# A transformer block's key and value projection as full 32-bit matmuls, its convolution taps all on VectorE, and its convolution projections ahead of the index queries

### Which function is being tuned?

```python
h = rmsnorm(x, norm_mix)                       # x: 2048 x 1024, float32
u = h @ w_in                                   # conv GLU | q | k | v | idx q | idx k | idx head weights | gates
# convolution branch
a, gt = u_conv[:, :512], u_conv[:, 512:]
c = causal_depthwise_conv(a * sigmoid(gt), conv_w, width=31) + conv_b
y_conv = silu(layernorm(c)) @ w_conv_out
# sparse attention branch
score = sum_h w_idx[h] * relu(q_idx[h] @ k_idx.T)      # 8 index heads, causal
keep the 256 highest-scoring keys of each query        # exact top-k
y_attn = softmax(q @ k.T / 8 - slope * distance)[kept] @ v @ w_attn_out   # 8 heads, one k and v
x = x + (sigmoid(g_A) * y_conv + sigmoid(g_B) * y_attn) @ w_out
x = x + (silu(hf @ w_gate) * (hf @ w_up)) @ w_down     # hf = rmsnorm(x)
out = rmsnorm(x)
```

### Which lines change?

The tokens are no longer split: the gain is multiplied into the key and value weights once (`KVW`), and TensorE multiplies 32-bit weights with 32-bit tokens as they arrive, in pieces of 256 columns in all but the first and last step of a group. The token buffer grows from 3 to 8 pairs. All four channel groups run their taps on VectorE; the diagonals go. The convolution's first four projections come ahead of the index queries. The values are turned by a transpose instead of a product with a stacked identity.

```diff
-    XR_PAIRS, DIAGONALS, BUILT_AHEAD = 3, 12, 8
+    NR, NS, XR_PAIRS = 5, 3, 8
...
-    DVE_TAPS = [(ch, k) for ch in range(0, KC, 2) for k in range(TAPS)]
+    DVE_TAPS = [(ch, k) for ch in range(KC) for k in range(TAPS)]
...
+    IN_ORDER = [("conv", n) for n in range(4)] + [("qi", n) for n in range(N_Q)] + [("conv", n) for n in range(4, N_CONV)]
...
             if g == 2:
-                ORDER += {0: [("qi", 0)], 1: [("qi", 1)], 3: [("qi", 2)], 4: [("qi", 3), ("wi", 0)], 6: [("conv", 0)], 7: [("wi_turn", 0), ("conv", 1)]}.get(k, [])
+                ORDER += {0: [("conv", 0)], 1: [("conv", 1)], 2: [("conv", 2)], 3: [("conv", 3)], 4: [("qi", 0)], 5: [("qi", 1)], 6: [("qi", 2)],
+                          7: [("qi", 3)]}[k] + some(dve_taps, 4 * int(k > 1))
...
             if g == GROUPS - 1:
-                ORDER += [("idx", u) for u in IDX_OF[0][2 * k:2 * k + 2]] + some(dve_taps, 2) + some(pe_taps, int(k > 4))
-                ORDER += {1: [("conv", 2)], 3: [("conv", 3)], 5: [("conv", 4)], 7: [("conv", 5)]}.get(k, [])
+                ORDER += [("idx", u) for u in IDX_OF[0][3 * k - 6:3 * k - 3] if k > 1] + some(dve_taps, 7)
+                ORDER += {0: [("wi", 0)], 1: [("wi_turn", 0)], 2: [("conv", 4)], 3: [("conv", 5)], 5: [("conv", 6)], 6: [("conv", 7)]}.get(k, [])
...
     for n, u in enumerate([u for gr in range(1, GROUPS) for u in IDX_OF[gr]]):
-        ORDER += BEFORE.get(n, []) + [("idx", u)] + some(dve_taps, 1 + n % 2) + some(pe_taps, 2)
+        ORDER += BEFORE.get(n, []) + [("idx", u)] + some(dve_taps, 2)
...
-            def x_round(n):
-                k = n % KD
-                dve.wait_ge(x_in[n // 2 % XR_PAIRS], 16 * (n // 2 // XR_PAIRS + 1))
-
-                if n >= 4:
-                    dve.wait_ge(kv_used, n - 3)
-                v.tensor_scalar(XS[:, n % 4, 0, :], XR[:, n % (2 * XR_PAIRS), :], vec[:, V_MIX + k:V_MIX + k + 1], None, ALU.mult).then_inc(x_hi, 1)
-
-            def x_rest(n):
-                k = n % KD
-                dve.wait_ge(x_hi, n + 1)
-                v.scalar_tensor_tensor(out=XS[:, n % 4, 1, :], in0=XR[:, n % (2 * XR_PAIRS), :], scalar=vec[:, V_MIX + k:V_MIX + k + 1],
-                                       in1=XS[:, n % 4, 0, :].bitcast(f32), op0=ALU.mult, op1=ALU.subtract).then_inc(x_lo, 1)
+            def weight_gains(c):
+
+                dve.wait_ge(w_in[c], 16)
+                for j in range(KD // N_KV):
+                    k = c * KD // N_KV + j
+                    ins = v.tensor_scalar(KVW[:, k, :], by_step(c)[:, j, :], vec[:, V_MIX + k:V_MIX + k + 1], None, ALU.mult)
+                ins.then_inc(kv_weighted, 1)
...
-                pe.wait_ge(x_lo, n + 1)
-                xh, xl = XS[:, n % 4, 0, :], XS[:, n % 4, 1, :]
-                o = PS[:, gr % 2, :]
-                mm(o, KVS[:, k, HI_K], xh, start=k == 0, stop=False)
-                mm(o, KVS[:, k, HI_K], xl, start=False, stop=False)
-                mm(o, KVS[:, k, LO_K], xh, start=False, stop=k == KD - 1)
-
-                o = PS[:, 2 + gr % 2, :]
-                both, vh = KVS[:, k, HI_V.start:LO_V.stop], KVS[:, k, HI_V]
-                if k == 0:
-                    mm(o, both, xh, start=True, stop=False)
-                ins = mm(o[0:DH, :], vh, xl, start=False, stop=False)
-                if k:
-                    ins = mm(o, both, xh, start=False, stop=k == KD - 1)
+                pe.wait_ge(x_in[n // 2 % XR_PAIRS], 16 * (n // 2 // XR_PAIRS + 1))
+                pieces = [slice(0, GT)] if k in (0, KD - 1) else [slice(0, GT // 2), slice(GT // 2, GT)]
+                for rows, bank, cols in ((P, gr % 2, COLS_K), (DH, 2 + gr % 2, COLS_V)):
+                    for piece in pieces:
+                        ins = mm(PS[0:rows, bank, piece], KVW[:, k, cols], XR[:, n % (2 * XR_PAIRS), piece], start=k == 0, stop=k == KD - 1)
                 ins.then_inc(kv_used, 1)
...
-                elif kind == "tap":
-                    ch, k = TAP_ITEMS[i]
-                    if k == 0:
-
-                        pe.wait_ge(kv_kept, GROUPS - 1)
-                        pe.wait_ge(glu_done, ch + 1)
-                    pe.wait_ge(diagonal_built, i + 1)
-                    mm(PS[:, TAP_BANK[ch], 0:OWN].rearrange("p (b n) -> p b n", b=2), DG[:, i % DIAGONALS, :],
-                       GLU[:, ch, :, HALO - TAPS + 1 + k:HALO - TAPS + 1 + k + P], start=k == 0, stop=k == TAPS - 1).then_inc(tap_pe, 1)
```

More of the change, by code:

```diff
@@ L29 @@
 KV_COLS = 3 * DH + HEADS
-HI_K, HI_W, HI_V, LO_V, LO_K, LO_W = (slice(0, P), slice(P, P + HEADS), slice(P + HEADS, KV_COLS), slice(KV_COLS, KV_COLS + DH),
-                                      slice(KV_COLS + DH, KV_COLS + DH + P), slice(KV_COLS + DH + P, 2 * KV_COLS))
+COLS_K, COLS_W, COLS_V = slice(0, P), slice(P, P + HEADS), slice(P + HEADS, KV_COLS)
 MASKED = -3.0e37
@@ L39 @@
 N_KV, N_CONV, N_Q = 2, 2 * KC, HEADS * DH // P
-C_QI = N_KV
-C_CONV = C_QI + N_Q
-C_Q = C_CONV + N_CONV
+C_IN = N_KV
+C_Q = C_IN + N_Q + N_CONV
 C_GB = C_Q + N_Q
@@ L66, in build_block @@
     mm = nc.tensor.matmul
-    NR, NS = 5, 3
-    XR_PAIRS, DIAGONALS, BUILT_AHEAD = 3, 12, 8
+    NR, NS, XR_PAIRS = 5, 3, 8
     def slot_of(c):
@@ L76, in used @@
         return c - N_KV + 1
-    WHOLE = range(C_QI, C_CO)
+    WHOLE = range(0, C_CO)
     def hi_count(c):
@@ L96, in idx_before, with place_of @@
         return IDX.index((g, h - 1, b)) + 1
-    FIRST_CHUNK = {"qi": C_QI, "conv": C_CONV, "q": C_Q, "gate": C_GB, "co": C_CO}
+    IN_ORDER = [("conv", n) for n in range(4)] + [("qi", n) for n in range(N_Q)] + [("conv", n) for n in range(4, N_CONV)]
+    FIRST_CHUNK = {"q": C_Q, "gate": C_GB, "co": C_CO}
     def chunk_of(kind, n):
+        if (kind, n) in IN_ORDER:
+            return C_IN + IN_ORDER.index((kind, n))
         return FIRST_CHUNK[kind] + (n // 2 if kind == "co" else n)
-    TAP_ITEMS = [(ch, k) for ch in range(1, KC, 2) for k in range(TAPS)]
-    TAP_BANK = {1: 0, 3: 2}
-    DVE_TAPS = [(ch, k) for ch in range(0, KC, 2) for k in range(TAPS)]
-    pe_taps, dve_taps = ([("tap", i) for i in range(len(TAP_ITEMS))], [("dve_tap", i) for i in range(len(DVE_TAPS))])
+    def place_of(c):
+        kind, n = IN_ORDER[c - C_IN] if c < C_Q else (None, 0)
+        return {"qi": n, "conv": N_Q + n, None: c - N_KV}[kind]
+    DVE_TAPS = [(ch, k) for ch in range(KC) for k in range(TAPS)]
+    dve_taps = [("dve_tap", i) for i in range(len(DVE_TAPS))]
     def some(queue, n):
@@ L120, in build_block @@
             if g == 0:
-                ORDER += {2: [("own_squares", 0)], 4: [("ahead", C_QI)], 6: [("own_rstd", 0), ("ahead", C_QI + 1)]}.get(k, [])
+                ORDER += {2: [("own_squares", 0)], 4: [("ahead", C_IN)], 6: [("own_rstd", 0), ("ahead", C_IN + 1)]}.get(k, [])
             if g == 1:
-                ORDER += [("own_spread", 0)] * (k == 0) + [("norm", k)] + [("ahead", C_QI + 2)] * (k == 5)
+                ORDER += [("own_spread", 0)] * (k == 0) + [("norm", k)] + [("ahead", C_IN + 2)] * (k == 5)
             if g == 2:
-                ORDER += {0: [("qi", 0)], 1: [("qi", 1)], 3: [("qi", 2)], 4: [("qi", 3), ("wi", 0)], 6: [("conv", 0)], 7: [("wi_turn", 0), ("conv", 1)]}.get(k, [])
+                ORDER += {0: [("conv", 0)], 1: [("conv", 1)], 2: [("conv", 2)], 3: [("conv", 3)], 4: [("qi", 0)], 5: [("qi", 1)], 6: [("qi", 2)],
+                          7: [("qi", 3)]}[k] + some(dve_taps, 4 * int(k > 1))
             if g >= 1:
@@ L131, in build_block @@
             if g == GROUPS - 1:
-                ORDER += [("idx", u) for u in IDX_OF[0][2 * k:2 * k + 2]] + some(dve_taps, 2) + some(pe_taps, int(k > 4))
-                ORDER += {1: [("conv", 2)], 3: [("conv", 3)], 5: [("conv", 4)], 7: [("conv", 5)]}.get(k, [])
+                ORDER += [("idx", u) for u in IDX_OF[0][3 * k - 6:3 * k - 3] if k > 1] + some(dve_taps, 7)
+                ORDER += {0: [("wi", 0)], 1: [("wi_turn", 0)], 2: [("conv", 4)], 3: [("conv", 5)], 5: [("conv", 6)], 6: [("conv", 7)]}.get(k, [])
     g = GROUPS - 1
-    BEFORE = {0: [("scale", g - 1), ("keep", g), ("cols", g)], 2: [("conv", 6)], 3: [("sums", g)], 4: [("rest", g - 1), ("rstd", g)],
-              6: [("conv", 7)], 8: [("spread", g), ("turn", g)], 10: [("scale", g)], 14: [("rest", g)], 28: [("q", 0)]}
+    BEFORE = {0: [("scale", g - 1), ("keep", g), ("cols", g)], 2: [("sums", g)], 4: [("rest", g - 1), ("rstd", g)],
+              7: [("spread", g), ("turn", g)], 9: [("scale", g)], 12: [("rest", g)], 28: [("q", 0)]}
     for n, u in enumerate([u for gr in range(1, GROUPS) for u in IDX_OF[gr]]):
-        ORDER += BEFORE.get(n, []) + [("idx", u)] + some(dve_taps, 1 + n % 2) + some(pe_taps, 2)
+        ORDER += BEFORE.get(n, []) + [("idx", u)] + some(dve_taps, 2)
     ORDER += dve_taps + [("first", 0), ("highs", 0), ("signed", 0)]
@@ L143, in build_block @@
     for i in range(BITS):
-        ORDER += [("try", i)] + some(beside, int(i > 0)) + some(pe_taps, 2)
+        ORDER += [("try", i)] + some(beside, int(i > 0))
```

(90 more changed lines are left out.)

### What does the profiler show before the change?

How to read it: one execution, slowest core, us unless ns; L and a number is a source line. 1 busy time by engine, 2 the same in 40 slices (tenths; PEclk the granted TensorE clock), 3 DMA queues, 4 the chain that set the end, 5 groups by cost and what they waited for, 6 DMA issues and landing times.

```text
span 682.8 us, 8661 instructions; the slowest of 8 cores (675.4 to 682.8 us)
## 1 busy us (share of the span) xinstructions
PE 562.2 (82%) x3129; PEld 481.1 (70%) x3129; DVE 441.8 (65%) x780; ACT 346.6 (51%) x638; POOL 184.0 (27%) x132
## 2 busy tenths in 40 slices
PE   2678997989996999752178788788799999999993
PEld 1456775758785888651067677776799999999993
DVE  7596759546899889899987787562433333333333
ACT  2433333426865984985065677444544444444441
POOL 6661412400000000341580000165232222222223
PEclk9998998989999899985578999999899999999998
DMA  8942530102002247431000000236366555556531
GB/s 224 325 131 88 166 106 32 62 32 61 1 32 93 81 139 249 153 120 31 0 0 1 1 1 0 94 101 208 112 196 185 186 186 186 185 185 185 184 95 62
DMA packets 20282, 76.44 MB, mean 112 GB/s; under 512 B 2256, under 2 KB 2384, under 8 KB 19728
## 3 DMA queue, kind: packets, MB, share of 16 engines
q1 hardware_dynamic: 18368, 69.07, 31.5%
q10 hardware_dynamic: 1872, 6.82, 3.3%
HBM read 74.83 MB, written 1.05 MB: 111 GB/s over the span
## 4 chain that ended last, share of the span: by engine, by line
PE 51%; DVE 27%; ACT 10%; issue 6%; DMA 4%; POOL 1%; SPq 0%; DVEq 0%; POOLq 0%; ACTq 0%
PE PS L1210 11%; PE PS L1185 8%; PE PS L1176 6%; PE PS L1175 6%; PE PS L1174 6%; DVE TIE L890 6%; DMA XR<-x_columns 4%; PE PS L1343 3%; DVE SC L813 2%; ACT PROBS L673 2%; ACT SINK L633 2%; DVE PROBS L1079 1%; PE PS L1319 1%; DVE XS L764 1%; ACT RELU L605 1%
## 5 line engine op out<-in xcount | busy, mean ns | idle before, releaser
L420 POOL TENSOR_TENSOR WS<-RAW,WS 128x1024 fp32r<-128x1024 f32 x38 | 90.9, 2398 | 363.0 <-ACT WS L514 363.0
L1185 PE MATMUL PS<-XN,RAW 128*128 128x256 f32 (+1 forms) x512 | 131.4, 417 | 10.0 <-DVE QS L772 5.2
L1185 PEld LDWEIGHTS PS<-XN,RAW 128*128 128x128 f32 x512 | 103.4, 203 | 35.2 <-DVE QS L772 5.6
L514 ACT ACTIVATE WS<-RAW 128x1024 fp32r<-128x1024 f32 x82 | 86.2, 1052 | 28.8 <-PE PS L1210 28.8
L1176 PE MATMUL PS<-HF,WS 128*128 128x256 f32 x352 | 99.6, 283 | 0.0
L1175 PE MATMUL PS<-HF,WS 128*128 128x256 f32 x352 | 99.6, 283 | 0.0
L1174 PE MATMUL PS<-HF,WS 128*128 128x256 f32 x352 | 99.6, 283 | 0.0
L1143 DVE TENSOR_TENSOR HP<-PS,TS 128x256 f32<-128x256 f32 x22 | 9.3, 424 | 115.5 <-PE PS L1176 115.5
L1175 PEld LDWEIGHTS PS<-HF,WS 128*128 128x128 f32 x352 | 67.5, 192 | 0.8
L1174 PEld LDWEIGHTS PS<-HF,WS 128*128 128x128 f32 x352 | 67.5, 192 | 0.8
L1176 PEld LDWEIGHTS PS<-HF,WS 128*128 128x128 f32 x352 | 67.5, 192 | 0.0
(11 more groups left out here) (248 smaller groups left out, 1181.3 us busy)
## 6 DMA issues: line engine op xcount, KB each, us to landing
RAW<-weights SPq DMA_DIRECT2D x114, 512.0 KB, 3.6
XR<-x_columns ACTq DMA_DIRECT2D x13, 512.0 KB, 4.6
XR<-x_columns SPq DMA_DIRECT2D x3, 512.0 KB, 9.5
M<-distances SPq DMA_DIRECT2D x1, 1536.0 KB, 7.5
XT<-own_columns SPq DMA_DIRECT2D x1, 1280.0 KB, 17.1
ROWS<-own_rows SPq DMA_DIRECT2D x1, 1024.0 KB, 12.7
XO<-own_rows SPq DMA_DIRECT2D x1, 1024.0 KB, 5.3
out<-NY SPq DMA_DIRECT2D x2, 512.0 KB, 2.7
```

The source lines that it names most:

```text
L420: ins = g.tensor_tensor(out=split_of(c, 1), in0=raw_of(c), in1=split_of(c, 0).bitcast(f32), op=ALU.subtract)
L514: a.activation(split_of(c, 0), raw_of(c), ACT.Copy).then_inc(w_hi, 1)
L1185: ins = mm(PS[:, bank, 0:n], RAW[:, c % NR, P * k:P * (k + 1)], XN[:, k, 0:n], start=k == 0, stop=k == KD - 1)
```

### How long did it take before?

| quantity | value |
|---|---|
| median time of 3 runs | 684.71 us (679.76 to 698.86) |
| the profiled execution's own time | 684.85 us |
| its span, slowest core | 682.8 us |
| spans of the 8 cores | 675.4 to 682.8 us |
| TensorE matmul busy | 562.2 us (82%) |
| VectorE busy | 441.8 us (65%) |
| ScalarE busy | 346.6 us (51%) |
| GpSimd busy | 184.0 us (27%) |
| chain that ended last | TensorE 51%, VectorE 27%, ScalarE 10%, DMA 4% |

### Faster or slower?

Change in run time: +1.5%.

The changed kernel took 694.52 us, median of 4 runs (692.5 to 723.74), where the kernel before took 684.63 us in the same comparison: a ratio of 1.0149, 95% interval 1.0096 to 1.0203. It is slower by about 10 us. The kernel before itself varies from 679.6 to 684.8 us, with medians of 684.6, 683.7 and 684.3 us in the three comparisons used here, so differences of 1 or 2 us between kernels carry nothing.

What follows compares the result with a forecast made beforehand. Up to the threshold search, at about 207 us, TensorE leads and VectorE closes. Projections 15 us earlier and VectorE's 125 us from about 46 us, with waits, end it at 189, 18 us sooner; the rest unchanged: 668 us, range 658 to 682.

Steps and rivals of the forecast that it cites:

- TensorE gains 9 us net: Before the threshold search: TensorE's key steps add 18 us, its 62 taps going saves 27 us, net minus 9.
- the projections begin 15 us earlier: Own-token projections on TensorE: begin near 40 us instead of 55.5, if eight token buffers keep the transfers ahead.
- VectorE, with 23 us less to do, closes the stage at 189 us: Up to the search: VectorE loses 55 us of splits, gains 32 us of taps; stage ends 18 us sooner.
- The 32-bit key step: TensorE's key steps: eight passes at 0.216, 1.72 us against 1.15; thirty-two steps take 55 us for 37.
- Sixteen key steps: Before the own-token projections: 28 us, some 32 with a few at half clock, starting near 6 to 8 us.
- 125 us of work "from about 46 us on": VectorE before the search: 64 us of taps, 36 of score additions, about 25 of key, value and query splits.
- what stands behind the search: The threshold search and everything after it: claimed to keep their work.
- The rival named in the prediction: Before the search: key steps stall on tokens, taps pile up, stage ends at 207, kernel 685 us; no separate chance.

### Why was the prediction wrong?

The forecast was 668 us, 18 us sooner, from three steps: TensorE gains 9 us net, the projections begin 15 us earlier, and VectorE, with 23 us less to do, closes the stage at 189 us. The measured time is 694.5 us (694.3 in the comparisons below), 10 us later. None of the three came out as put.

**Main cause: the taps moved to VectorE, in the stretch where VectorE was to close the stage.** With half of the taps given back to TensorE and all else as changed, the kernel took 687.9 us instead of 694.3; with the old key steps the same move cost 12.9 us (681.9 to 694.8). Leaving 60 of the taps out took the changed kernel to 679.0 us, which is still 11 us above the forecast; that part lies, as far as the runs show, in the two steps told next. The prediction took VectorE's work as one sum, 31.8 + 23.4 us of splits against 32 us of taps. But the splits ran in the first 56 us and beside the key steps, as TensorE's supply, and the taps can't start before the first gated projection, at 64.23 us. VectorE's busy time fell from 41.3 to 11.9 us in the first 56 us and rose from 46.6 to 50.8 us in the 53 from 155 to 208 us, where 22 scores had two taps ahead of each: where nothing else came between, 1.58 us a score instead of 1.32.

**The 32-bit key step was mis-sized, and this took the other gain.** It was put at eight passes of 0.216 us, 1.72 us, against 1.15, in all 18 us more. Between two projections it measured 2.07 against 1.16 us, which over 32 steps makes an estimated 29 us more. The values' weight tile of 64 columns between tiles of 128 adds 0.34 us: with 128 columns for the values too, the step took 1.73 us. Less an estimated 27 us for TensorE's taps, TensorE's work didn't fall by 9 us but stayed as it was, busy 562.2 us before and 564.4 after; where TensorE leads, the 32-bit steps cost 6.0 us (681.9 to 687.9 with half of the taps on TensorE). Where VectorE leads they change nothing (694.8 to 694.3).

**The early start didn't come.** The projections were to begin near 40 us and began at 53.3, before at 55.5. The waits for VectorE's splits were gone, as forecast, and TensorE worked 43.7 instead of 30.4 of the first 56 us: the longer steps filled the time. The first matmul waited for tokens until 10.0 us instead of 6 to 8. Sixteen key steps, for which 32 us were forecast, took 20.4 us up to 30.5 and 20.0 us from 33.3 to 53.3, about 2 us of it the keys' sums and turns. Between the eighth step and the ninth TensorE idled 2.25 us for the statistics of the own rows, whose transfer of 14.38 us starts the chain that ended last.

**What VectorE's long stage was made of.** The forecast gave VectorE 125 us of work "from about 46 us on", with 18 us of waits. The work was sized well: from the first gated projection at 64.23 us to the search at 217.42, VectorE was busy 120 us of 153. It was 18 us late at the start, and had 33 us of waits. Moving 36 taps forward gave back 3.7 us only, as TensorE's wait for scaled keys grew from 12.3 to 19.3 us. In the last 53 us ahead of 208 us TensorE's mean granted clock was 0.71 where it had been 1.00, so part of that time it was at the lower of its levels of 2.4 and 1.2 GHz. It was 0.50 from 180 to 185 us, behind a wait of 8.89 us for scaled keys, and again from 195 to 210 us, where TensorE had begun to wait 0.4 to 1.3 us for a relu ahead of each score. One query projection, on the path at 206.29 us, took 6.31 us where sixteen such passes take 3.45 at full clock. The Trainium skill's page "TensorE: Matmul & The Clock Gate" says, under "What's actually happening", that the throttled clock is the default and activity releases it; this stretch agrees. No run kept the clock up and the taps on VectorE, so the clock's own share is open.

The order was free as far as two executions show: with it alone the kernel took 681.6 and 682.1 us, beside 679.6 to 684.8 for the kernel before. And what stands behind the search kept its time, 474.8 and 475.1 us, as forecast. The rival named in the prediction, key steps that stall on tokens and taps that pile up behind the last scores, at 685 us, was near in its second half, with too small a price. The taps piled up between the scores, the last of them 10.7 us ahead of the last score, and TensorE stalled on tokens only at the start, until 10.0 us.

### What carries over to other kernels?

Work freed on an engine pays only in the stretch where it lay. Sum what an engine loses and gains by stretches, bounded by when each input is ready, and ask of each which engine closes it. When a split operand is replaced by a full-width one, the same trade runs on TensorE: waits for the splitter become passes, so count the passes' real spacing, shape changes included, before counting the waits as gain. And two changes on one path don't add: the same key steps cost 6.0 us where TensorE led (half of the taps on it) and nothing where VectorE led (all taps on it).

### What was not expected of the hardware?

- A 64-column 32-bit weight tile between 128-column ones cost 0.34 us in each key step (2.07 us against 1.73 with 128 columns throughout), seen as pauses of 0.33 and 0.39 us ahead of the weight loads. Fewer columns made the step longer. The same change of width in the split key steps cost nothing that their starts show, 0.23 and 0.24 us apart.
- In this kernel 62 taps on TensorE cost less than 60 on VectorE (8.9 against 15.3 us of the kernel's time), although by estimate they occupy TensorE for 27 us (124 passes at 0.216) and VectorE for about 30.
